# Scores from keys stacked high over low: two products in place of three, with the low parts moved by ScalarE

## The diff under test

Keys now stand as `k_parts`: for each head 128 rows, its high part in the head's own 64 rows and its low part in the other 64. The high part of the queries stands twice, in both halves of the rows. One product over 128 rows gives high by high and high by low; a second, over 64 rows, gives the low queries by the high keys. ScalarE writes the second head's high part into its own array and copies the low parts, which GpSimd now writes in place into `k_f`, to the other rows. The scores, gates and scan of the two heads of a pair are separate steps, with a step of other work between them.

```diff
-                ("v", 0): [("av", a, 1), ("av", a, 2), ("wt", a, 3), ("wt", a, 4), ("z", p)],
+                ("v", 0): [("av", a, 1), ("wt", a, 3), ("wt", a, 4), ("z", p, 0), ("av", a, 2), ("z", p, 1)],
...
                 steps.insert(0, ("keys", p, g))
+                if g:
+                    steps.append(("moved", p, g - 1))
+            elif g == 0:
+                steps.insert(0, ("moved", p, 2))
...
-                act.activation(k_hi[:, c0:c0 + n], k_f[:, c0:c0 + n], ACT.Copy).then_inc(k_hi_done, 1)
+                act.activation(k_parts[:, 0, c0:c0 + n], k_f[:, c0:c0 + n], ACT.Copy).then_inc(k_hi_done, 1)
+                act.activation(k_parts[head_rows(1), 1, c0:c0 + n], k_f[head_rows(1), c0:c0 + n], ACT.Copy).then_inc(k_hi_done, 1)
+
+            def keys_moved(p, g):
+                c0, n = GROUPS[g]
+                act.wait_ge(k_lo_done, 3 * p + g + 1)
+                for e in range(2):
+                    act.activation(k_parts[head_rows(1 - e), e, c0:c0 + n], k_f[head_rows(e), c0:c0 + n], ACT.Copy).then_inc(k_moved, 1)
...
             act.wait_ge(q_scaled, 1)
-            act.activation(q_hi[:, :, :], q_f[:, :, :], ACT.Copy).then_inc(q_hi_done, 1)
+            for e in range(2):
+                act.activation(q_twice[head_rows(e), e, :, :], q_f[head_rows(e), :, :], ACT.Copy).then_inc(q_hi_done, 1)
+            for e in range(2):
+                act.activation(q_twice[head_rows(1 - e), e, :, :], q_f[head_rows(e), :, :], ACT.Copy).then_inc(q_hi_done, 1)
+            for g in range(3):
+                keys_moved(0, g)
             conv_gate(0)
-            gates_of(0)
+            gates_of(0, 0)
+            gates_of(0, 1)
...
                 if p and kind == "k":
-                    dve.wait_ge(k_lo_done, 3 * (p - 1) + g + 1)
+                    dve.wait_ge(k_moved, 6 * (p - 1) + 2 * g + 2)
...
-            def scores(p):
-                pe.wait_ge(k_lo_done, 3 * p + 3)
+            def scores(p, e):
+                pe.wait_ge(k_moved, 6 * p + 6)
                 if p == 0:
-                    pe.wait_ge(q_lo_done, 1)
-                    pe.wait_ge(q_scaled, 1)
+                    pe.wait_ge(q_lo_done, 2)
+                    pe.wait_ge(q_hi_done, 4)
                     pe.wait_ge(unit_evac, FIRST)
...
-                        for s, m in PASSES:
-                            last = pe.matmul(ps[:, Z_BANKS[g], 0:cols], q[s][rows, p, :], keys[m][rows, c0:c0 + cols],
-                                             start=(s == m == 0), stop=(s == 1))
+                    pe.matmul(ps[:, Z_BANKS[g], 0:cols], q_twice[:, e, p, :], k_parts[:, e, c0:c0 + cols], start=True, stop=False)
+                    last = pe.matmul(ps[:, Z_BANKS[g], 0:cols], q_lo[rows, p, :], k_parts[rows, e, c0:c0 + cols], start=False, stop=True)
+                    last.then_inc(z_ready, 1)
...
-            scores(0)
-            for n in range(CH + 2, QC):
+            scores(0, 0)
+            conv_or_query(CH + 2)
+            scores(0, 1)
+            for n in range(CH + 3, QC):
                 conv_or_query(n)
```

More of the change, by code:

```diff
@@ L139, in hybrid_block @@
             [("raw_w", [P, 3, PIECE], F32)])
-        xt_back, k_hi, k_lo, k_f, v_f, raw_k = region(
+        xt_back, k_parts, k_f, v_f, raw_k = region(
             "region_keys", 4 * T + 2,
             [("xt_back", [P, KD // 2, T], F32)],
-            [("k_hi", [P, T], F32R), ("k_lo", [P, T], F32R), ("k_f", [P, T], F32), ("v_f", [P, T + 2], F32)],
+            [("k_parts", [P, 2, T], F32R), ("k_f", [P, T], F32), ("v_f", [P, T + 2], F32)],
             [("raw_k", [P, 4, PIECE], F32)])
@@ L163, in hybrid_block @@
         mix_lo = keep("mix_lo", [P, 2 * CH, P], F32R)
-        q_f, q_hi, q_lo, raw_q = region(
-            "region_q", 3 * CH * P,
-            [("q_f", [P, CH, P], F32), ("q_hi", [P, CH, P], F32R), ("q_lo", [P, CH, P], F32R)],
+        q_f, q_twice, q_lo, raw_q = region(
+            "region_q", 4 * CH * P,
+            [("q_f", [P, CH, P], F32), ("q_twice", [P, 2, CH, P], F32R), ("q_lo", [P, CH, P], F32R)],
             [("raw_q", [P, PIECE], F32)])
@@ L227, in hybrid_block @@
         q_scaled, q_hi_done, q_lo_done = sem("q_scaled"), sem("q_hi_done"), sem("q_lo_done")
-        unit_ready, unit_evac, k_hi_done, k_lo_done = sem("unit_ready"), sem("unit_evac"), sem("k_hi_done"), sem("k_lo_done")
+        unit_ready, unit_evac, k_hi_done, k_lo_done, k_moved = (
+            sem("unit_ready"), sem("unit_evac"), sem("k_hi_done"), sem("k_lo_done"), sem("k_moved"))
         z_ready, z_evac, scanned = sem("z_ready"), sem("z_evac"), sem("scanned")
@@ L310, in h_bank, with head_rows @@
             return (t_bank(("h", 0)), t_bank(("h", 1)), GU_BANKS[1], GU_BANKS[2])[k // 2]
+        def head_rows(e):
+            return slice(DH * e, DH * e + DH)
         def z_count(p, e, g):
@@ L462, in keys_lo @@
                 c0, n = GROUPS[g]
-                pool.wait_ge(k_hi_done, 3 * p + g + 1)
-                pool.tensor_tensor(k_lo[:, c0:c0 + n], k_f[:, c0:c0 + n], k_hi[:, c0:c0 + n].bitcast(F32),
+                pool.wait_ge(k_hi_done, 6 * p + 2 * g + 2)
+                pool.tensor_tensor(k_f[:, c0:c0 + n], k_f[:, c0:c0 + n], k_parts[:, 0, c0:c0 + n].bitcast(F32),
                                    ALU.subtract).then_inc(k_lo_done, 1)
@@ L573, in keys_hi, with gates_of @@
                     act.wait_ge(z_ready, 6 * p)
-                act.activation(k_hi[:, c0:c0 + n], k_f[:, c0:c0 + n], ACT.Copy).then_inc(k_hi_done, 1)
-            def gates_of(p):
+                act.activation(k_parts[:, 0, c0:c0 + n], k_f[:, c0:c0 + n], ACT.Copy).then_inc(k_hi_done, 1)
[5 more added lines that the diff above has]
+                    act.activation(k_parts[head_rows(1 - e), e, c0:c0 + n], k_f[head_rows(e), c0:c0 + n], ACT.Copy).then_inc(k_moved, 1)
+            def gates_of(p, e):
                 if p:
                     act.wait_ge(t_ready, t_count(("wt", p - 1, 4)))
[L579 to L583, removed]
+                for g, (c0, n) in enumerate(GROUPS):
+                    act.wait_ge(z_ready, z_count(p, e, g))
+                    act.activation(gates[:, e, c0:c0 + n], ps[:, Z_BANKS[g], 0:n], ACT.Sigmoid,
+                                   scale=-SCALE).then_inc(z_evac, 1)
             def transposed_hi(use):
@@ L624, in _ @@
                     keys_hi(*step[1:])
+                elif step[0] == "moved":
+                    keys_moved(*step[1:])
                 elif step[0] == "split":
@@ L629, in _ @@
                 elif step[0] == "z":
-                    gates_of(step[1])
+                    gates_of(*step[1:])
                 elif step[0] == "av" and step[2] == 4:
@@ L817, in transposed_lo, with scan @@
                 dve.tensor_tensor(lo_, src[0:r, 0:n], hi_.bitcast(F32), ALU.subtract).then_inc(t_free, 1)
[L819 to L826, removed]
+            def scan(p, e):
+                dve.wait_ge(z_evac, z_count(p, e, 2))
+                if p == e == 0:
+                    dve.wait_ge(floor_done, 3)
+                dve.tensor_tensor_scan(out=gates[:, e, :], data0=gates[:, e, :], data1=floor[:, :],
+                                       initial=1.0, op0=ALU.mult, op1=ALU.max).then_inc(scanned, 1)
             def attended_lo(p):
@@ L842, in _ @@
                 evac(i)
-            dve.wait_ge(q_hi_done, 1)
-            dve.tensor_tensor(q_lo[:, :, :], q_f[:, :, :], q_hi[:, :, :].bitcast(F32), ALU.subtract).then_inc(q_lo_done, 1)
+            for e in range(2):
+                dve.wait_ge(q_hi_done, e + 1)
+                dve.tensor_tensor(q_lo[head_rows(e), :, :], q_f[head_rows(e), :, :], q_twice[head_rows(e), e, :, :].bitcast(F32),
+                                  ALU.subtract).then_inc(q_lo_done, 1)
             conv_glu(0)
             conv_u(0)
-            scan(0)
+            scan(0, 0)
+            scan(0, 1)
             conv_glu(1)
@@ L875, in _ @@
                 elif step[0] == "z":
-                    scan(step[1])
+                    scan(*step[1:])
                 elif step[0] == "av" and step[2] == 4:
@@ L1051, in project @@
                 last.then_inc(unit_ready, 1)
-            def scores(p):
-                pe.wait_ge(k_lo_done, 3 * p + 3)
+            def scores(p, e):
+                pe.wait_ge(k_moved, 6 * p + 6)
                 if p == 0:
-                    pe.wait_ge(q_lo_done, 1)
-                    pe.wait_ge(q_scaled, 1)
+                    pe.wait_ge(q_lo_done, 2)
+                    pe.wait_ge(q_hi_done, 4)
                     pe.wait_ge(unit_evac, FIRST)
[L1059 to L1065, removed]
-                        for s, m in PASSES:
-                            last = pe.matmul(ps[:, Z_BANKS[g], 0:cols], q[s][rows, p, :], keys[m][rows, c0:c0 + cols],
-                                             start=(s == m == 0), stop=(s == 1))
-                        last.then_inc(z_ready, 1)
+                rows = head_rows(e)
+                for g, (c0, cols) in enumerate(GROUPS):
```

(8 more changed lines are left out.)

## What the kernel has to compute

```python
hn = _rmsnorm(h, mix_norm_g[i])
proj = jnp.einsum('bld,dc->blc', hn, w_in[i])
q, k, v, ca, cg = jnp.split(proj, ...)
# per block of 128 queries and head (8 heads of 64):
z = jnp.einsum('bqhd,bkhd->bhqk', qi, k).astype(jnp.float32) * scale
log_beta = jax.nn.log_sigmoid(z)
log_1m_beta = jnp.where(mask, jax.nn.log_sigmoid(-z), 0.0)
rev = lax.cumsum(log_1m_beta, axis=3, reverse=True)
excl = ...                                   # rev, shifted by one key
w = jnp.where(mask, jnp.exp(log_beta + excl), 0.0)
out = jnp.einsum('bqhk,bkhd->bqhd', w, v)
```

## Where the time went without the edit

| | |
|---|---|
| time, median of 3 runs | 308.94 us (308.6 to 309.39) |
| the profiled execution's own time | 311.12 us |
| its span, slowest core | 309.3 us |
| spans of the eight cores | 301.9 to 309.3 us |
| busy, TensorE products | 292.8 us (95%) |
| busy, VectorE | 223.9 us (72%) |
| busy, ScalarE | 151.2 us (49%) |
| busy, GpSimd | 90.1 us (29%) |

### One profiled run, no edit

The page is one execution under the profiler, slowest core; times in us unless marked ns, Lnnn a source line. Parts: engine busy times, 40 slices in busy tenths (PEclk is TensorE's granted clock), DMA queues, the critical chain, the costliest instruction groups (busy, mean ns, idle before and its releaser), DMA issues.

```text
span 309.3 us, 4335 instructions; the slowest of 8 cores (301.9 to 309.3 us)
## 1 busy us (share of the span) xinstructions
PE 292.8 (95%) x1596; PEld 259.7 (84%) x1596; DVE 223.9 (72%) x306; ACT 151.2 (49%) x233; POOL 90.1 (29%) x74
## 2 busy tenths in 40 slices
PE   8779999999999999997999989999999999999991
PEld 3669999998998999997999858778888888888881
DVE  2369506787879988897547597479877797778944
ACT  4398203330146022522225759757865578655742
POOL 3056023004469936871210146960000000000001
PEclk9978899988999999999999999988888888888998
DMA  6999236666210020102032779999999999990001
GB/s 139 261 312 347 114 82 192 215 201 233 102 69 0 2 69 20 51 0 70 0 138 51 288 212 321 310 316 350 326 343 326 305 336 331 337 333 4 0 2 68
DMA packets 16149, 55.48 MB, mean 179 GB/s; under 512 B 1920, under 2 KB 2688, under 8 KB 16128
## 3 DMA queue, kind: packets, MB, share of 16 engines
q1 hardware_dynamic: 16128, 55.20, 54.7%
HBM read 54.67 MB, written 0.52 MB: 178 GB/s over the span
## 4 chain that ended last, share of the span: by engine, by line
PE 75%; DVE 9%; POOL 5%; DMA 4%; ACT 3%; issue 1%; SPq 1%; POOLq 0%; ACTq 0%; DVEq 0%
PE ps L1188 19%; PE ps L1049 18%; PE ps L1210 10%; PE ps L998 9%; PE ps L1012 6%; PE ps L1067 4%; DMA xt_front<-window_t 4%; PE ps L1103 4%; DVE conv L722 3%; POOL late L470 3%; PE ps L1088 2%; POOL early L470 2%; DVE early L728 1%; DVE v_f L801 1%; DVE v_lo L817 1%
## 5 line engine op out<-in xcount | busy, mean ns | idle before, releaser
L1049 PE MATMUL ps<-ht_hi,early 128*128 128x346 f32 (+1 forms) x288 | 73.0, 328 | 0.7 <-DVE u L699 0.7
L1049 PEld LDWEIGHTS ps<-ht_hi,early 128*128 128x128 f32 x288 | 50.7, 190 | 1.9 <-issue 1.6
L1049 PE MATMUL ps<-ht_lo,early 128*128 128x346 f32 (+1 forms) x144 | 46.4, 322 | 0.0
L1188 PE MATMUL ps<-late,h_hi 128*128 128x512 f32 x96 | 33.7, 435 | 0.0
L722 DVE SCALAR_TENSOR_TENSOR conv<-u,par,conv 128x128 f32<-128x128 f32 x68 | 33.1, 548 | 0.1
L495 POOL TENSOR_SCALAR var<-sumsq 128x1 f32<-128x1 f32 x1 | 0.2, 190 | 97.3 <-ACT junk L682 97.3
L574 ACT ACTIVATE k_hi<-k_f 128x346 fp32r<-128x346 f32 (+1 forms) x12 | 5.7, 492 | 46.3 <-DVE k_f L796 46.3
L1188 PE MATMUL ps<-early,h_hi 128*128 128x512 f32 x80 | 28.0, 435 | 0.0
L1049 PEld LDWEIGHTS ps<-ht_lo,early 128*128 128x128 f32 x144 | 27.4, 190 | 0.0
L998 PE MATMUL ps<-x_own_t,raw 128*128 128x158 f32 (+1 forms) x192 | 27.3, 305 | 0.0
L1210 PE MATMUL ps<-late,act_hi 128*128 128x512 f32 x80 | 27.3, 425 | 0.0
(11 more groups left out here) (162 smaller groups left out, 627.8 us busy)
## 6 DMA issues: line engine op xcount, KB each, us to landing
raw<-weights SPq DMA_DIRECT2D x52, 512.0 KB, 7.9
raw_k<-weights SPq DMA_DIRECT2D x16, 512.0 KB, 9.2
raw_w<-weights SPq DMA_DIRECT2D x9, 512.0 KB, 9.0
raw_floor<-weights SPq DMA_DIRECT2D x8, 512.0 KB, 9.4
xt_back<-window_t SPq DMA_DIRECT2D x4, 520.0 KB, 13.2
raw_u<-weights SPq DMA_DIRECT2D x4, 512.0 KB, 9.5
raw_q<-weights SPq DMA_DIRECT2D x4, 512.0 KB, 10.3
xt_front<-window_t SPq DMA_DIRECT2D x3, 520.0 KB, 11.2
```

The costliest lines, as they stand in the source:

```text
L1049: last = pe.matmul(ps[:, unit_bank(i), 0:cols], w[s][:, k, :], ht[m][:, k, c0:c0 + cols], start=(k == 0 and s == m == 0), stop=(k == KD - ...
L1188: last = pe.matmul(ps[:, GU_BANKS[f % 3], :], ht2[s][:, 2 * j + k, :], w[m][:, k, :], start=(j == k == 0 and s == m == 0), stop=(j == 3 an ...
```

## Measured

The edit cost 4.6% of the run time.

The change makes the kernel slower: 322.99 us (median of 4 runs, 322.26 to 323.91) beside 309.16 us before, a ratio of 1.0462 with a 95% interval of 1.0415 to 1.0509. That is 13.8 us more, and outside the predicted range of 307.4 to 310.8 us.

What follows compares the result with a forecast made beforehand. The prediction took TensorE, busy 95% of the span, as the bound. It set 4.2 us saved against 2.1 + 1.2 + 0.4 + 0.9 = 4.6 lost, 0.4 net, so 309.2 us, range 307.4 to 310.8.

Steps and rivals of the forecast that it cites:

- 4.2 us saved by 24 products fewer: Scores of all four pairs: six fewer products each save about 1.07 us in the first, 1.05 in each other; 4.2 gross.
- 4.6 us lost by ScalarE's copies: All pairs: 2.1 us ahead of the first scores, 1.2 and 0.4 in later passages, 0.9 in waits for low parts.
- the step that gave the new products the old price: Score products in all pairs: each still priced as before, 0.18 us in the first pair, 0.175 us in a later one.
- The wait ahead of the first scores: First pair: twelve key-size and four query-size copies, 7.2 us from 49.67, start the scores near 56.9; 2.1 us lost.
- the delay shifts what stands behind it: First pair: the 96 products behind the late first scores, 14.48 us long, shift along with them.
- the doubled key copy in the second pair: ScalarE's transposed copies stand behind two key copies, not one: three passages grow by 0.42 us each, 1.2 us lost.
- 0.4 us in the fourth: Fourth pair: one passage through ScalarE stands behind the doubled key copy; 0.4 us lost.
- the scores' waits for moved low parts: Three later pairs: scores wait for the last moved low part, estimated at 0.3 us each, 0.9 us lost.
- 3.15 us saved: Three later pairs: six fewer score products save 1.05 us in each.
- strongest rival for a slower end: All nine later key groups, not four: doubled key copy adds five passages of 0.42 us, 311.3 us; slower by over 0.3%: 0.35.

## Afterwards

### Why the prediction was wrong

The prediction was a barely changed time, 309.2 us: 4.2 us saved by 24 products fewer, 4.6 us lost by ScalarE's copies. Measured were 322.99 us beside 309.16.

**The main cause: the step that gave the new products the old price.** The prediction took 0.175 us per product from the rows of the kernel before and multiplied it by 24. But the change puts a product over 128 rows and one over 64 rows in turn, and in this order they start 0.35 us apart, not 0.16: each weight load begins together with its own product, where before it began 0.15 us ahead, beneath the product before. One head's three groups took 1.37 us with nine products (128.28 to 129.65 us on core 6 before); they take 2.1 us with six (134.05 to 136.16 on core 0 after, the last counted with 0.35). So the term was a loss of some 0.75 us per head, 6 us over eight heads, in place of 4.2 us saved. With the low queries padded by zeros, so that both products use 128 rows, the distance is 0.16 us again, and the kernel took 303.52 us beside 296.56 and 297.32 for the kernel before. On cores without the stretches at a granted clock of 0.81 that leaves 6.5 us of a loss of 16. And of two kernels with six projections ahead of the first scores and not two, run on one chip, such cores took 301.4 us with the padding and 309.0 without. So the alternation, with what follows from it, makes 8 to 10 of the 16 us. The Trainium skill, "TensorEngine Tiling (Array Packing)", section Key Properties, says that "Changing tiling mode (not just tile) drains the TensorE". The traces agree: in the kernel before the step from the first head's rows to the second's, both 64 rows high, keeps the products close (starts at 129.65 and 129.67), and only the step between heights costs 0.19 us.

**The wait ahead of the first scores: the mechanism was right, its size was not.** The prediction had 2.1 us for the scores that start late because ScalarE makes sixteen copies first. The copies came at 0.52 and 0.66 us, not 0.42 and 0.55, and TensorE idled 4.42 us where it had idled about 0.7: 3.7 us.

**What the prediction left out: the clock behind that wait.** After the 4.4 us without work the granted clock was 0.54 for 7.2 us. The kernel before with nothing added but such a wait (13 copies that nobody reads) took 303.21 us beside 296.56 and 297.32, which is 6 to 7 us for a wait 3.8 us longer. With the zero-padded queries and the wait filled by 20 products that nobody reads, the sixteen projection products behind the first scores took 2.32 us and not near 4, and the kernel was 4.5 to 5 us over the kernel before and not 6.2 to 7. So the low clock behind this wait costs some 1.5 to 3 us. The stretches at a granted clock of 0.81 further on explain nothing of the difference: core 0 of the kernel after had none and took 310.1 us, core 0 of the kernel before had three and took 304.8.

**That the delay shifts what stands behind it was right, but not through TensorE alone.** The prediction had TensorE's 96 products shift along. With two projections moved into the wait, just its length, those products were done earlier, and the time was 301.13 us, the same as with useless filling (301.16), because TensorE then waited 4.89 us for VectorE. VectorE takes the convolution's next part only after the scans, and these follow the scores. That fewer copies ahead of the scores would give this part back follows from it, but no run tried it.

**The later pairs: the second was priced right, the third was not.** The prediction had 1.2 us for the doubled key copy in the second pair, 0.4 us in the fourth, 0.9 us for the scores' waits for moved low parts (an estimate without a row behind it), and 3.15 us saved. The traces give the length of each stage, here from the first key copy on and in us; the last stage ends at the first transposes of the SwiGLU's gated product:

| stage, ending at | before, core 0 | before with the wait alone, core 3 | padded queries, core 0 | after, core 0 |
|---|---|---|---|---|
| first pair's scores | 5.1 | 8.9 | 8.8 | 8.8 |
| second pair's key products | 17.5 | 20.4 | 18.3 | 21.1 |
| second pair's scores | 22.4 | 22.4 | 23.6 | 23.6 |
| third pair's scores | 32.7 | 32.7 | 34.2 | 35.1 |
| fourth pair's scores | 34.9 | 34.9 | 34.4 | 38.0 |
| transposes of the SwiGLU | 43.9 | 43.9 | 43.5 | 45.8 |

The added wait alone lengthens the first two stages and no later one. With padded queries the third stage is 1.2 us longer, as the prediction had it, and the fourth 1.5 us, although its scores save about 1 us: the chain of waits of the third pair, which before ran through TensorE alone, now runs through VectorE and ScalarE, three times through a second key copy of 0.49 us. The last two stages are 0.4 us shorter each, not 1. The scores waited 0.19 us for moved low parts, in two pairs, and not 0.3 in three. So the later pairs lose some 1.9 us where the prediction had 0.65 gained. No run took these copies away by themselves, nor the new order in which the two heads' scores, gates and scans are made, so how the 1.9 us divide between them stays open. In the column of the kernel after, 1.5 of the 38.0 us are low clock behind TensorE's wait of 2.12 us in the fourth pair.

The prediction's strongest rival for a slower end was that the doubled key copy delays the chain in all nine later key groups, which gave 311.3 us, outside its own range. In the kernel after it stands in the chain in seven of the nine, so the rival had its mechanism nearly right, but neither the alternation nor the low clock.

### What to carry to other kernels

Price a product by its neighbours as well as by its size: where a product over fewer rows follows one over all rows, look whether the weight load still starts under the product before, and pad the small operand with zeros where it does not: a product over 128 rows cost no more here than one over 64, 0.16 us. Before moving work to an engine that is half idle over the span, add up its chain at the one place where another engine waits for it. A long idle gap on TensorE can cost its length and then slow products behind it: here the gap of 4.4 us was followed by the lower clock on all eight cores, one of 2.1 us on three undisturbed cores of four, the 0.7 us ahead of the old scores on two of eight. Filling the gap helped only with the second part, as another engine waited for the same late result.

### What the runs showed of the hardware

Alternating products of 128 and 64 rows, 346 columns each, start 0.35 us apart at a granted clock of 1.00, and either kind by itself 0.16 us apart. ScalarE's copies of 346 columns over 128 rows took 0.49 us each and had come 0.38 us apart, overlapping; in the kernel after, where copies over 128 and 64 rows alternate or copies over 64 rows follow each other, and with the added wait, where each copy over 128 rows waits for the one before, they came 0.52 us apart. What ends the overlap in the kernel after was not tried.

After 4.4 us without a product the granted clock was 0.5, the level of 1.2 GHz, for 6.8 us on core 0 after and 10.2 on core 7; with products that nobody reads in that gap it stayed at 1.00 there on all eight cores. The kernel before, with 0.7 us without a product, shows the same level behind it on cores 1 and 4, and on the other six not.
